# The weight stream of a transformer block, laid out in HBM by groups of eight partitions

## The chip, the cores and the metric

The kernel runs on the 8 cores of one Trainium2 chip, as one program with different data on each core. The metric is the time of the slowest core on the device, in microseconds (us). Three runs of the kernel before took 563.35, 564.0 and 566.95 us; the median is 564.0 us.

## The reference

One residual block over a sequence of 256 tokens with 2048 channels, in float32:

```
h = rms_norm(x, norm1_w)
p = h @ w_in                         # 2048 x 6152 columns: mLSTM heads and attention heads
hm = mlstm_chunkwise(conv+silu of q, k; v; gates)  -> per-head norm, sigmoid gate
ha = diff_attention(normed q, k; v)                -> per-head norm
x = x + concat(hm, ha) @ w_out       # 2048 x 2048
h = rms_norm(x, norm2_w)
x = x + (silu(h @ w_gate) * (h @ w_up)) @ w_down   # d_ff = 5632
```

There are far more weights than activations: every weight is read from memory once per core and used for 64 tokens (for 256 tokens where keys are formed).

## The kernel before, in words

A core owns one of four chunks of 64 tokens and one of two halves of the output columns (and of the heads). It keeps the activations in SBUF and reads its half of all weights as one stream. The stream is cut into 348 blocks of 128 partitions by 1024 floats, in the order in which TensorE uses them: attention keys and queries, mLSTM keys and queries, the output gate, attention values, part of `w_out`, mLSTM values, the rest of `w_out`, eleven slices of gate and up weights, and `w_down`. Two blocks are a group (8 KB in each partition, 1 MiB).

SBUF has a ring of 15 groups (`ring`) and four more (`spare`), 19 MiB in all. `plan()` writes the list `TRANSFERS` ahead of time: which group or pair of groups is read by which transfer, into which slot, and after which used group (`after`). From `WIDE_FROM` on most transfers hold two groups: 16 KB in each partition, 2 MiB. There are 50 transfers of one group and 61 of two groups, and at the end five smaller ones from the array `single`, for the last four blocks.

In memory the transfers of one group lie in the array `weights` and those of two in `wide`. Both have 128 rows, one for each partition; a row holds that partition's pieces of all transfers, one behind the other, and 1024 floats (`PITCH`) at its end. A piece is thus 8 or 16 KB that lie together, and the next partition's piece of the same transfer is a whole row further on.

All of these transfers are issued by SyncE (SP) from one queue, in order: `load` waits until the slot's group has been used (`group_used`, counted by TensorE) and starts one DMA over 128 partitions. The first group is read by two DMAs of half a group (L321, L322), among the loads of the normed input (`x_win`) and the constants. TensorE waits for a group's landing in `take` (a semaphore that counts to 16 for each transfer) and multiplies in `both_halves`: per block two matmuls of 512 columns over 64 of TensorE's columns each (L387). ScalarE and VectorE split the first 48 blocks' keys into high and low parts, evict results and do the softmax, the gates and the norms; `_stream` prepares the arrays on the host.

Of the kernel before, what the change touches and what calls it, by code (L numbers as in the profile page):

```python
# [28 lines left out]
P = 128  # L29
# [18 lines left out]
CH = 2 * NG  # L48
# [8 lines left out]
G_FIRST = 4  # L57
SPARE = 4
PITCH = 1024


C_MQ, C_MK, C_MV, C_MO, C_IF = 0, 512, 1024, 2048, 3072
# [28 lines left out]
def plan():  # L91


    bases = {1: list(range(RING + SPARE)), 2: list(range(0, RING - 1, 2)) + list(range(RING, RING + SPARE, 2))}
    freed = [-1] * RING + [(used_after(B_MO) - 1, used_after(B_MV))[n // 2] for n in range(SPARE)]
    uses, place, out, g = [0] * (RING + SPARE), {1: 0, 2: 0}, [], 0
    while g < GROUPS_W:
        count = 2 if WIDE_FROM <= g and g + 2 <= WIDE_TO else 1
        options = [(max(freed[n:n + count]), n, count) for n in bases[count]]
        if count == 2 and RING % 2:  # L100
            options.append((freed[RING - 1], RING - 1, 1))
        after, slot, count = min(options)
        out.append(Transfer(g, count, slot, after, uses[slot], place[count]))
        uses[slot] += 1
        place[count] += 1
        freed[slot:slot + count] = [g + count - 1] * count
        g += count
    return out


TRANSFERS = plan()
# [52 lines left out]
def block_kernel(nc, x_win, consts, weights, wide, single, out):  # L164
    ctx = ExitStack()
    with ctx:
# [11 lines left out]
        s = Signals(*[ctx.enter_context(nc.semaphore(n)) for n in SIGNALS])  # L178
        x_landed = [ctx.enter_context(nc.semaphore(f"x_landed{b}")) for b in range(4)]
        w_landed = [ctx.enter_context(nc.semaphore(f"w_landed{r}")) for r in range(RING + SPARE)]  # L180
# [107 lines left out]
        def slots(n, count):  # L288

            return ring[:, n:n + count] if n < RING else spare[:, n - RING:n - RING + count]  # L290

        def slot(g):

            return slots(AT[g].slot + g - AT[g].group, 1)[:, 0]

        def landed(g):

            return w_landed[AT[g].slot], 16 * (AT[g].uses + 1)

        def load(sp, t):  # L300

            if t.after >= 0:
                sp.wait_ge(s.group_used, t.after + 1)
            row = 2 * CH * t.count
            source = {1: weights, 2: wide}[t.count][:, row * t.place:row * (t.place + 1)]
            sp.dma_start(slots(t.slot, t.count), source.rearrange("p (g b n) -> p g b n", g=t.count, b=2)).then_inc(w_landed[t.slot], 16)

        def x_block(t, k):

# [5 lines left out]
        @block.sync  # L315
        def _(sp):

            for b in range(XB):
                sp.dma_start(xn[:, b], x_win[b]).then_inc(x_landed[b], 16)
                if b == 0:  # L320
                    sp.dma_start(slot(0)[:, 0], weights[:, 0:CH]).then_inc(s.first_landed, 16)  # L321
                    sp.dma_start(slot(0)[:, 1], weights[:, CH:2 * CH]).then_inc(landed(0)[0], 16)  # L322
                for g in range(max(1, X_GROUPS * b), X_GROUPS * (b + 1)):
                    load(sp, AT[g])
                if b == 1:
                    sp.dma_start(par[:, R_PAD:], consts[:, R_PAD:]).then_inc(s.late_landed, 16)
            for t in TRANSFERS:
                if 4 * X_GROUPS <= t.group < SINGLE // 2:
                    load(sp, t)
            for n in range(SINGLE, BLOCKS - 1):  # L330
                if n % 2 == 0:
                    sp.wait_ge(s.group_used, AT[n // 2].after + 1)
                sp.dma_start(slot(n // 2)[:, n % 2], single[n - SINGLE]).then_inc(single_landed[n - SINGLE], 16)
            for j in range(2):

                c = slice(NG * j, NG * (j + 1))
                sp.dma_start(slot(GROUPS_W - 1)[:, 1, c], single[3 + j, :, 0:NG]).then_inc(single_landed[3 + j], 16)
            for j in range(2):
                cols = slice(FS * j, FS * (j + 1))
                sp.wait_ge(s.out_ready, j + 1)  # L340
                sp.dma_start(out[:, cols], result[:, cols]).then_inc(s.out_stored, 16)
            sp.wait_ge(s.out_stored, 32)
# [803 lines left out]
def _tiles(w, rows=None):  # L1146

    t = w.reshape(-1, P, w.shape[1])
    return t if rows is None else t[rows]


def _stream(a, side):


    w_in = np.roll(a["w_in"], -CH * side, axis=0)

    def cols(c, n):
        return _tiles(w_in[:, c:c + n])

    mqk = np.concatenate([cols(C_MK, NG), cols(C_MQ, NG)], axis=2)  # L1160
    aqk = np.stack([cols(C_AK, CH).reshape(-1, 2, P, CH), cols(C_AQ, CH).reshape(-1, 2, P, CH)], axis=1).reshape(-1, P, CH)
    own_first = np.roll(a["w_out"], -CH * side, axis=1)
    w_out = _tiles(own_first, OUT_ROWS).reshape(KT, P, 2, CH).transpose(0, 2, 1, 3).reshape(-1, P, CH)
    ff = [_tiles(np.roll(a[n], -CH * side, axis=0), FF_ROWS).reshape(KT, P, 2, SLICES, FS) for n in ("w_gate", "w_up")]
    ff = np.stack(ff, axis=4).transpose(3, 0, 1, 2, 4, 5).reshape(-1, P, CH)
    down = _tiles(a["w_down"][:, CH * side:CH * (side + 1)], DOWN_ROWS)
    blocks = np.concatenate([aqk, mqk, cols(C_MO, CH), cols(C_AV, CH), w_out[:KT - LATE], cols(C_MV, CH),
                             w_out[KT - LATE:], ff, down])
    def packed(count):

        part = [blocks[2 * t.group:2 * (t.group + count)].transpose(1, 0, 2).reshape(P, -1) for t in TRANSFERS
                if t.count == count and t.group < SINGLE // 2]
        return np.concatenate(part + [np.zeros((P, PITCH), blocks.dtype)], axis=1)

    single = np.zeros((5, P, CH), blocks.dtype)
    single[:3] = blocks[SINGLE:-1]
    single[3:, :, :NG] = blocks[-1].reshape(P, 2, 2, FS).transpose(2, 0, 1, 3).reshape(2, P, NG)
    return packed(1), packed(2), single
# [46 lines left out]
```

## Time and profile before

| | |
|---|---|
| median of 3 runs | 564.0 us |
| the profiled execution's own time | 564.2 us |
| its span on the slowest core (core 7) | 562.4 us |
| spans of the 8 cores | 559.2 to 562.4 us |
| TensorE matmul, weight load: share of the span | 81%, 39% |
| VectorE, ScalarE, GpSimd | 16%, 16%, 1% |
| moved by DMA | 185.40 MB in 18023 packets, 330 GB/s mean |

The profile's page is that of the slowest core. Busy shares are means over stages that differ, so the stages are read from the row of 40 slices (14.06 us each) and from windows. The DMA share is the mean busy share of the core's 16 DMA engines, and GB/s what they moved together. A matmul's busy time is modelled, so a TensorE that shows 81% need not be at its peak.

### The profile page before, as it was taken

How to read it: one execution, taken by the hardware profiler on the slowest of the kernel's cores; microseconds unless marked ns; L12 is line 12 of the kernel's file. 1: busy time of each engine (PE TensorE's matmuls, PEld its weight loads, DVE VectorE, ACT ScalarE, POOL GpSimd, SP SyncE). 2: the span in 40 equal slices, each digit the busy share in tenths (PEclk: the TensorE clock that was granted, in tenths of full speed). 3: DMA queues.
4: the chain of work that ended last, by engine and by line, in shares of the span. 5: the costliest groups of instructions: out<-in, count | busy, mean ns of one | idle time of the engine just before them, and what ended most of it. 6: DMA issues, size and time to landing. Idle time of an engine off the chain costs nothing.

```text
span 562.4 us, 5172 instructions; the slowest of 8 cores (559.2 to 562.4 us)
## 1 busy us (share of the span) xinstructions
PE 456.6 (81%) x2240; PEld 221.8 (39%) x2240; DVE 91.2 (16%) x205; ACT 91.3 (16%) x179; POOL 4.4 (1%) x18
## 2 busy tenths in 40 slices
PE   5999999999999999796686767758767766767686
PEld 4667669984866663322121122212212211212121
DVE  3354437385031001100000000000000000000001
ACT  3265345333515210200000000000000000000000
POOL 3000000000000000000000000000000000000000
PEclk9999999999999999899888897888788899898989
DMA  8999999999999999999999999999999999999995
GB/s 232 325 337 332 314 327 336 332 340 336 326 332 341 334 332 341 334 336 337 334 345 337 329 337 333 344 336 341 340 331 345 337 348 333 339 339 344 341 336 194
DMA packets 18023, 185.40 MB, mean 330 GB/s; under 512 B 2128, under 2 KB 2512, under 8 KB 3920
## 3 DMA queue, kind: packets, MB, share of 16 engines
q1 hardware_dynamic: 17856, 185.02, 97.6%
q8 instruction: 18, 0.29, 0.2%
q10 hardware_dynamic: 144, 0.05, 0.0%
q14 instruction: 5, 0.04, 0.0%
HBM read 184.80 MB, written 0.26 MB: 329 GB/s over the span
## 4 chain that ended last, share of the span: by engine, by line
PE 65%; DMA 19%; another core or an unknown queue 11%; SPq 1%; ACT 1%; DVE 1%; issue 1%; DVEq 0%
PE bank L387 39%; DMA ring<-wide 9%; DMA ring<-single 7%; PE bank L504 5%; PE bank L516 5%; DMA ring<-weights 4%; PE bank L460 2%; PE bank L428 2%; PE bank L431 2%; PE bank L432 2%; PE bank L414 2%; PE bank L394 2%; PE bank L416 1%; PE bank L417 1%
## 5 line engine op out<-in xcount | busy, mean ns | idle before, releaser
L387 PE MATMUL bank<-ring,work 128*64 128x512 f32 x692 | 173.0, 643 | 64.2 <-DMA ring<-wide 62.7
L387 PEld LDWEIGHTS bank<-ring,work 128*64 128x64 f32 x692 | 49.4, 146 | 180.0 <-DMA ring<-wide 87.7
L387 PE MATMUL bank<-spare,work 128*64 128x512 f32 x184 | 56.9, 768 | 27.0 <-DMA spare<-wide 25.1
L842 ACT ACTIVATE work<-bank 128x256 f32<-128x256 f32 x11 | 4.2, 384 | 258.9 <-PE bank L387 258.9
L387 PEld LDWEIGHTS bank<-spare,work 128*64 128x64 f32 x184 | 15.2, 173 | 65.4 <-issue 31.9
L897 DVE TENSOR_TENSOR w_lo<-ring,w_hi 128x1024 fp32r<-128x1024 f32 (+1 forms) x32 | 30.4, 955 | 37.1 <-ACT w_hi L708 36.9
L1133 DVE TENSOR_TENSOR work<-work,bank 128x256 f32<-128x256 f32 x11 | 4.6, 421 | 174.1 <-ACT work L842 174.1
L708 ACT ACTIVATE w_hi<-ring 128x1024 fp32r<-128x1024 f32 (+1 forms) x32 | 26.4, 840 | 29.0 <-PE bank L432 18.5
L387 PE MATMUL bank<-ring,taps 128*64 128x512 f32 x128 | 29.7, 600 | 0.0
L504 PE MATMUL bank<-pt,xn 128*128 128x256 f32 x128 | 28.7, 382 | 0.0
L428 PE MATMUL bank<-w_hi,ht_hi 128*128 128x512 f32 x64 | 26.1, 408 | 1.4 <-DVE w_lo L897 1.4
L516 PE MATMUL bank<-ring,work 128*64 128x256 f32 x240 | 26.7, 380 | 0.0
L504 PEld LDWEIGHTS bank<-pt,xn 128*128 128x128 f32 x128 | 24.0, 190 | 5.9 <-issue 2.8
L432 PE MATMUL bank<-w_lo,ht_hi 128*128 128x512 f32 x64 | 25.1, 392 | 0.0
L431 PE MATMUL bank<-w_hi,ht_lo 128*128 128x512 f32 x64 | 25.1, 392 | 0.0
L387 PE MATMUL bank<-ring,heads 128*64 128x512 f32 x96 | 21.3, 593 | 0.0
L516 PEld LDWEIGHTS bank<-ring,work 128*64 128x64 f32 x240 | 17.0, 137 | 9.1 <-issue 0.8
L414 PE MATMUL bank<-ht_hi,w_hi 128*128 128x256 f32 x64 | 19.4, 303 | 0.1
L1126 DVE COPY work<-bank 128x256 f32<-128x256 f32 x11 | 4.7, 424 | 91.4 <-PE bank L394 91.4
L417 PE MATMUL bank<-ht_hi,w_lo 128*128 128x256 f32 x64 | 18.1, 282 | 0.0
L416 PE MATMUL bank<-ht_lo,w_hi 128*128 128x256 f32 x64 | 18.1, 282 | 0.0
L802 ACT ACTIVATE work<-bank,par 128x256 f32<-128x256 f32 x32 | 13.4, 470 | 27.3 <-PE bank L504 27.3
(194 smaller groups left out, 312.4 us busy)
## 6 DMA issues: line engine op xcount, KB each, us to landing
ring<-wide SPq DMA_DIRECT2D x48, 2048.0 KB, 53.6
ring<-weights SPq DMA_DIRECT2D x47, 1024.0 KB, 31.6
spare<-wide SPq DMA_DIRECT2D x13, 2048.0 KB, 51.7
xn<-x_win SPq DMA_DIRECT2D x4, 512.0 KB, 15.0
spare<-weights SPq DMA_DIRECT2D x2, 1024.0 KB, 48.5
ring<-single SPq DMA_DIRECT2D x3, 512.0 KB, 41.9
ring<-weights SPq DMA_DIRECT2D x2, 512.0 KB, 8.3
ring<-single SPq DMA_DIRECT2D x2, 256.0 KB, 33.3
```

The costliest lines, as they stand in the source:

```text
L387: mm = pe.matmul(dst[halves[h], :], lhs, w[:, NG * h:NG * (h + 1)], start=first, stop=last, skip_group_check=True)
L414: pe.matmul(dst, w_hi[:, c], ht_hi[:, k, :], start=k == 0 and b % 2 == 0, stop=False, skip_group_check=True)
L416: pe.matmul(dst, w_hi[:, c], ht_lo[:, k, :], start=False, stop=False, skip_group_check=True)
L417: mm = pe.matmul(dst, w_lo[:, c], ht_hi[:, k, :], start=False, stop=k == KT - 1, skip_group_check=True)
L428: mm = pe.matmul(dst[:], ht_hi[:, k, own_t], w_hi[:, c], start=k == 0, stop=False)
L431: pe.matmul(dst[:], ht_lo[:, k, own_t], w_hi[:, c], start=False, stop=False)
L432: mm = pe.matmul(dst[:], ht_hi[:, k, own_t], w_lo[:, c], start=False, stop=k == KT - 1)
L504: mm = pe.matmul(bank[2 + i % 2][:, SEQ * j:SEQ * (j + 1)], x_block(t, k), pt[:, t, SEQ * kind:SEQ * (kind + 1)], start=j == 0 and t == 0, ...
L516: mm = pe.matmul(dst[halves[h], DV * j:DV * (j + 1)], gs[kind][:, k, o:o + T], w[:, NG * h + DV * j:NG * h + DV * (j + 1)], start=k == 0 a ...
L708: act.activation(w_hi[:, at:at + cols], slot(g)[:, block % 2, 0:cols], ACT.Copy).then_inc(s.hi_done, 1)
L802: a = act.activation(gs[kind][:, k, :], bank[2 + i % 2][:, SEQ * j:SEQ * (j + 1)], ACT.Copy, scale=par[:, R_N1 + k:R_N1 + k + 1])
L897: dve.tensor_tensor(w_lo[:, at:at + cols], slot(block // 2)[:, block % 2, 0:cols], w_hi[:, at:at + cols].bitcast(F32), ALU.subtract).then_ ...
```

## The change

The constant `ROWS = 8` is new. `weights` and `wide` now have 16 rows (regions) in place of 128. Region c holds the pieces of partitions 8c to 8c+7: first the eight pieces of the first transfer, one behind the other (64 KB for one group, 128 KB for two), then those of the next transfer, and so on, with 1024 floats at the end of the region. `rows_of` gives the source of a DMA as 16 regions by 8 pieces by the piece's floats; the destination is the same slot of the ring, given as 128 partitions by the piece's floats. The two half DMAs of the first group read the first and the second half of each piece. The number of transfers, their sizes, slots, waits and order stay as they were, and so do `x_win`, `consts` and `single`.

```
+ROWS = 8
...
+        def rows_of(region, row, place):
+
+            return region[:, ROWS * row * place:ROWS * row * (place + 1)].rearrange("c (j n) -> c j n", j=ROWS)
+
         def load(sp, t):
 
             if t.after >= 0:
                 sp.wait_ge(s.group_used, t.after + 1)
-            row = 2 * CH * t.count
-            source = {1: weights, 2: wide}[t.count][:, row * t.place:row * (t.place + 1)]
-            sp.dma_start(slots(t.slot, t.count), source.rearrange("p (g b n) -> p g b n", g=t.count, b=2)).then_inc(w_landed[t.slot], 16)
+            source = rows_of({1: weights, 2: wide}[t.count], 2 * CH * t.count, t.place)
+            sp.dma_start(slots(t.slot, t.count).rearrange("p g b n -> p (g b n)"), source).then_inc(w_landed[t.slot], 16)
...
-                    sp.dma_start(slot(0)[:, 0], weights[:, 0:CH]).then_inc(s.first_landed, 16)
-                    sp.dma_start(slot(0)[:, 1], weights[:, CH:2 * CH]).then_inc(landed(0)[0], 16)
+                    sp.dma_start(slot(0)[:, 0], rows_of(weights, 2 * CH, 0)[:, :, 0:CH]).then_inc(s.first_landed, 16)
+                    sp.dma_start(slot(0)[:, 1], rows_of(weights, 2 * CH, 0)[:, :, CH:2 * CH]).then_inc(landed(0)[0], 16)
...
-        part = [blocks[2 * t.group:2 * (t.group + count)].transpose(1, 0, 2).reshape(P, -1) for t in TRANSFERS
+        part = [blocks[2 * t.group:2 * (t.group + count)].transpose(1, 0, 2).reshape(P // ROWS, -1) for t in TRANSFERS
                 if t.count == count and t.group < SINGLE // 2]
-        return np.concatenate(part + [np.zeros((P, PITCH), blocks.dtype)], axis=1)
+        return np.concatenate(part + [np.zeros((P // ROWS, PITCH), blocks.dtype)], axis=1)
```

## Rows read from the trace of the kernel before

**Rows 1.** The page's 40 slices: TensorE busy tenths, DMA busy tenths, GB/s.

```profile
PE   5999999999999999796686767758767766767686
...
DMA  8999999999999999999999999999999999999995
GB/s 232 325 337 332 314 327 336 332 340 336 326 332 341 334 332 341 334 336 337 334 345 337 329 337 333 344 336 341 340 331 345 337 348 333 339 339 344 341 336 194
```

**Rows 2.** Windows of core 7: stretch, busy times, PEclk, DMA share, GB/s.

```profile
30.00:120.00 90.00, 89.51 (x566) 72.42 (x567) 46.43 (x95) 41.82 (x77) 0.00 (x0) 1.00 0.99 332
...
240.00:540.00 300.00, 211.80 (x820) 60.99 (x814) 9.30 (x22) 4.23 (x11) 0.00 (x0) 0.90 0.99 338
```

**Rows 3.** Chain that ended last, 240 to 345 us: start, duration, what.

```profile
292.71 3.65 PE bank L387 x16
296.37 2.54 another core or an unknown queue
298.91 0.04 issue
298.95 3.65 PE bank L387 x16
302.61 2.55 another core or an unknown queue
...
318.21 5.37 PE bank L387 x16
```

**Rows 4.** Who waited for whom, all engines: total us, times, longest us.

```profile
PE bank L387 <- DMA ring<-wide: 62.7, 31, 2.9
...
PE bank L387 <- DMA spare<-wide: 25.1, 9, 4.0
```

**Rows 5.** The page's DMA queues: packets, MB, share of 16 engines.

```profile
q1 hardware_dynamic: 17856, 185.02, 97.6%
```

**Rows 6.** The page's DMA issues: count, KB each, us from issue to landing.

```profile
ring<-wide SPq DMA_DIRECT2D x48, 2048.0 KB, 53.6
ring<-weights SPq DMA_DIRECT2D x47, 1024.0 KB, 31.6
spare<-wide SPq DMA_DIRECT2D x13, 2048.0 KB, 51.7
...
spare<-weights SPq DMA_DIRECT2D x2, 1024.0 KB, 48.5
...
ring<-weights SPq DMA_DIRECT2D x2, 512.0 KB, 8.3
```

**Rows 7.** DMA issues of the stretch from 150 to 180 us, same columns.

```profile
ring<-wide SPq DMA_DIRECT2D x4, 2048.0 KB, 17.9
```

**Rows 8.** Line 306, all issues of `load` for wide transfers: ns min/median/max.

```profile
L306 SPq DMA_DIRECT2D ring<-wide x48: 327/328/3532, 130.2 to 485.8; - x48
```

**Rows 9.** What SP's queue waited for: total us, times, longest us.

```profile
SPq L306 <- PE bank L387: 294.8, 67, 12.9
```

**Rows 10.** Windows in which the streams of cores 2, 3 and 5 run out.

```profile
core 2: us, PE busy (x) PEld busy (x) DVE busy (x) ACT busy (x) POOL busy (x), PEclk, DMA share, GB/s
...
553.00:556.00 3.00, 3.00 (x14) 0.79 (x10) 0.00 (x0) 0.00 (x0) 0.00 (x0) 0.81 0.53 203
...
core 3: us, PE busy (x) PEld busy (x) DVE busy (x) ACT busy (x) POOL busy (x), PEclk, DMA share, GB/s
...
553.00:556.00 3.00, 3.00 (x14) 0.85 (x12) 0.00 (x0) 0.00 (x0) 0.00 (x0) 0.81 0.40 154
...
core 5: us, PE busy (x) PEld busy (x) DVE busy (x) ACT busy (x) POOL busy (x), PEclk, DMA share, GB/s
552.00:556.00 4.00, 4.00 (x16) 1.11 (x14) 0.00 (x0) 0.00 (x0) 0.00 (x0) 0.81 0.44 169
```

## The prediction, made before the changed kernel ran

> **What bounds the kernel now.** I read the 40 slices first [rows 1]. The DMA engines are busy for 90% or more of every slice from the second to the last but one, at 314 to 348 GB/s, while TensorE falls to six or seven tenths from the seventeenth slice on. The windows say the same in two stages [rows 2]: from 30 to 120 us TensorE is busy for 89.51 of 90 us and the DMA share is 0.99 at 332 GB/s; from 240 to 540 us TensorE is busy for 211.80 of 300 us and the DMA share is again 0.99, at 338 GB/s. Third, the chain that ended last shows the later stage's beat [rows 3]: 3.65 us of matmuls, 2.55 us of pause, again and again. The pauses are put down to an unknown queue there, but the table of waits names them: TensorE waits 62.7 us in 31 waits for wide transfers into the ring and 25.1 us in 9 for those into the spare slots [rows 4]. A beat is 6.2 us, and 2 MiB (2.097 MB) at 338 GB/s is 6.2 us. So the weight stream is the bound, and the kernel's time is its bytes by its rate. One queue holds nearly all of it, at 97.6% of 16 engines over the span [rows 5]. SP isn't the limit: an issue takes 328 ns [rows 8], and SP itself waits 294.8 us for slots to come free [rows 9], with transfers that land 53.6 us after their issue queued ahead [rows 6].
>
> **What the change touches.** All DMAs from `weights` and `wide` [rows 6]: 61 of 2048 KB, 49 of 1024 KB and the two halves of 512 KB, 176128 KB or 180.36 MB. Bytes, slots, order and waits stay. No instruction of TensorE, VectorE or ScalarE is added or removed. SP issues as many DMAs as before; if a source of three dimensions cost several times 328 ns to issue, 111 such issues would still lie in SP's waits and behind a queue that is 50 us deep, so I cost that at nothing. That cover would be gone only at the first two half DMAs, where it is under 2 us.
>
> The base of the sum: 180.36 MB at 336 GB/s (332 and 338 weighted by the two windows) is 536.8 us. The span is 562.4 us, so 25.6 us are not this stream (the inputs, the constants, the small last transfers, the head and the tail). The profiled execution took 564.2 us, 1.8 us over its span and 0.2 us over the median of the runs. So **time = 27.4 us + 180.36 MB / rate**, and the change is a question of the rate alone. If the rate falls, TensorE's lead in the first 210 us goes first: wide transfers issued between 150 and 180 us land after 17.9 us [rows 7], some 6 MB of lead, which a stream slower by a quarter uses up within 80 us. From there the stream sets the end in every stage; the granted clock doesn't matter, since even the slow beat of 5.37 us of matmuls [rows 3] is shorter than 6.2 us.
>
> **Reading.** What the edit is about is the read side: one piece of 8 or 16 KB lies alone today; afterwards 64 or 128 KB lie together. How much a longer run gives can be bounded by the two sizes of today: the window with 8 KB pieces moves 332 GB/s, the one with 16 KB pieces 338 [rows 2], so doubling the run gave 1.8%, part of which may be the other work beside it. Upper end: the best slice, 348 GB/s [rows 1], held throughout. Lower end: nothing. Value taken: 338 to 343, under 2%.
>
> **Writing, and who writes where.** The other half of the edit is in the shapes. Today the outermost dimension is 128 on both sides. Afterwards it is 16 regions on the source and 128 partitions on the destination. [...] If two engines' shares now lead through the same way into SBUF for part of their rows, each of the two gets half of it there. The price from rows: when streams run out and the memory is no longer crowded, an engine moves 203/(16 x 0.53) = 23.9, 154/(16 x 0.40) = 24.1 and 169/(16 x 0.44) = 24.0 GB/s [rows 10]; in the long stage it is 338/(16 x 0.99) = 21.3 [rows 2]. So an engine by itself can do 24, and two that meet get 12 each if a way is no wider than that. With x the share of bytes that meet, the core's rate is 16 x 24 / (1+x) = 384/(1+x) GB/s. Lower end of the cost: x = 0, or ways that are wide enough, nothing. Upper end: x = 1, all pairs in step: 192 GB/s, 939 + 27 = 967 us. [...] Chance lags give x = 1/2, and the worst pair sets the pace, so I take x a little over that, 0.55: 248 GB/s, 728 + 27 = **755 us**. Own range, from x = 0.3 (295 GB/s) to x = 0.8 (213 GB/s): 638 to 873 us.
>
> [...]
>
> **The rivals.** *Faster, by longer runs:* shares of the engines stay harmless and the memory likes 64 KB runs. For it: 332 against 338 GB/s, and that the engines in the tail do 24 where they do 21.3 in the crowd, so the memory side is what holds them. Against it: the first number is small, and both sizes already are long. Price: 343 to 348 GB/s, 553 to 546 us; I take 551. *No change:* the runs don't matter, or the meeting is too little to show. It is hidden as long as 384/(1+x) is above 338, up to x = 0.14; that is the point from which the meeting decides. Here too belongs that the queue deals a transfer out in the same shares and packets as now, and the change doesn't do what it says. For it: the DMA share is 0.99 at either run length. Price: 564 us. *Slower for another reason*, shares of one engine lying in one part of memory at the same time as those of its neighbours: the regions keep the 1024 floats of padding between them, as the rows do now, so I give it no case of its own.
>
> **Chances.** The gain has a ceiling of 3% in these rows, the loss one of 70%. That the new shares meet has 0.64: the split into regions follows from the shapes, and a stream that is the bound at 0.99 has nowhere to hide it. No change has 0.16, faster 0.20. The three are also those of slower by over 1%, within 1%, and faster by over 1%, which is about what a measurement of this kernel can tell from no change. The predicted time is 755 us. The range goes from 550 us, which takes in no change and half of the faster case, to 872 us; above it lies a tenth of the slow case. What is left out is under 2 in 10.
>
> **What would show it.** If the shares meet: the DMA share stays near 0.99 while GB/s falls to about 248, from the first slices on, evenly; landing of wide transfers goes from 53.6 us to some 53.6 x 338/248 = 73 us; the beat goes from 6.2 to 8.5 us, with 3.65 us of matmuls and 4.8 us of pause; TensorE waits in the first 210 us as well. If longer runs help: GB/s of 341 or more in each long window at the same share. [...] The forecast is wrong if the stream holds 331 GB/s or more between 240 and 540 us; then either the shares are dealt out as today or the ways into SBUF are wide enough for two.

## The result, and the profile after

The changed kernel takes 827.5 us (median of 10 runs, 816.6 to 834.9) against 564.2 us before (10 runs). The ratio is 1.466, with a 95% interval from 1.460 to 1.472. The profiled execution took 827.1 us. It is slower, as forecast, inside the range (550 to 872 us) and inside the slow case's own range (638 to 873 us), 72 us above the predicted 755 us.

The page's 40 slices of the changed kernel's slowest core (20.6 us each), to be read beside [rows 1]:

```profile
PE   6789999796955566665556566565556656664565
...
DMA  8999999999999999999999999999999999999997
GB/s 211 237 235 239 239 241 237 238 241 222 220 218 220 220 225 218 222 222 228 224 223 222 220 228 220 223 218 226 218 220 220 223 219 222 218 221 227 220 228 211
DMA packets 18023, 185.40 MB, mean 225 GB/s; under 512 B 2128, under 2 KB 2512, under 8 KB 3920
```

The DMA engines are as busy as before, in as many packets of the same sizes, and move a third less. There are two levels: 235 to 241 GB/s from the second slice to the ninth, while the pieces are 8 KB, and 218 to 228 GB/s from the tenth on, with 16 KB pieces, until the last.

The spans of the cores differ now by 88 us, where they differed by 3 us:

```profile
core 0: 736.9 us, clock 0.867
core 1: 825.4 us, clock 0.810
...
core 7: 799.4 us, clock 0.829
```

Windows of core 1 and of core 0, with the columns of [rows 2] (busy times of PE, PEld, DVE, ACT, POOL; PEclk, DMA share, GB/s):

```profile
core 1: us, PE busy (x) PEld busy (x) DVE busy (x) ACT busy (x) POOL busy (x), PEclk, DMA share, GB/s
30.00:120.00 90.00, 86.22 (x507) 67.61 (x505) 42.39 (x83) 40.20 (x73) 0.00 (x0) 0.98 1.02 238
240.00:780.00 540.00, 323.46 (x988) 94.83 (x988) 14.16 (x35) 10.17 (x24) 0.00 (x0) 0.75 1.01 222
...
core 0: us, PE busy (x) PEld busy (x) DVE busy (x) ACT busy (x) POOL busy (x), PEclk, DMA share, GB/s
...
240.00:400.00 160.00, 94.05 (x336) 32.77 (x338) 6.11 (x16) 6.72 (x15) 0.00 (x0) 0.79 1.01 233
400.00:720.00 320.00, 198.83 (x718) 56.07 (x718) 8.04 (x19) 3.46 (x9) 0.00 (x0) 0.86 1.00 285
...
560.00:640.00 80.00, 53.61 (x224) 15.64 (x220) 2.96 (x7) 1.16 (x3) 0.00 (x0) 0.94 1.01 351
```

An engine of core 1 moves 222/16 = 13.9 GB/s in the long stage, where it moved 338/16 = 21.1 [rows 2]. Core 0 runs the same program and passes to 285 GB/s in the mean after 400 us, and to 351 GB/s from 560 to 640 us, while the other seven cores stay at 220 to 229 there. So an engine isn't slow by itself on the new shapes. That the rate differs between cores, and changes on one core in the middle of a uniform stage, also speaks against a cause that lies in the layout alone, as every core runs the same program on arrays of the same shape.

The chain of waits and the waits of core 1, which answer to [rows 3] and [rows 4], and the issues, which answer to [rows 6] and [rows 8]:

```profile
428.94 5.35 PE bank L391 x16
434.29 4.03 another core or an unknown queue
438.32 0.04 issue
```

```profile
PE bank L391 <- DMA ring<-wide: 152.1, 41, 5.5
...
PE bank L391 <- DMA spare<-wide: 60.8, 12, 7.3
```

```profile
ring<-wide SPq DMA_DIRECT2D x48, 2048.0 KB, 83.9
```

```profile
L310 SPq DMA_DIRECT2D ring<-wide x48: 536/537/8117, 147.1 to 714.1; - x48
```

The beat is 9.4 us where it was 6.2 us, and 2.097 MB at 222 GB/s is 9.4 us. TensorE's matmuls take 5.35 us of a beat instead of 3.65, at a granted clock of 0.75 in this stage against 0.90 [rows 2]; it still waits 4.0 us in each, so that costs nothing. An issue takes SP 537 ns instead of 328 ns, behind 84 us of queued transfers, and costs nothing either.

### The profile page after: what moved, and what is told of

The parts are those of the page before. It is cut to its first block, busy times and chain, and to the rows that moved or that the text cites. A ratio compares the mean times of both kernels' runs of the same rounds, so it can differ in the third digit from the quotient of the medians.

```text
span 825.4 us, 5172 instructions; the slowest of 8 cores (736.9 to 825.4 us)
## 1 busy us (share of the span) xinstructions
PE 556.3 (67%) x2240; PEld 248.3 (30%) x2240; DVE 91.2 (11%) x205; ACT 91.4 (11%) x179; POOL 4.4 (1%) x18
## 2 busy tenths in 40 slices
DMA packets 18023, 185.40 MB, mean 225 GB/s; under 512 B 2128, under 2 KB 2512, under 8 KB 3920
## 4 chain that ended last, share of the span: by engine, by line
PE 58%; another core or an unknown queue 29%; DMA 10%; SPq 1%; issue 1%; DVE 0%; ACT 0%; DVEq 0%
PE bank L391 42%; DMA ring<-weights 10%; PE bank L520 4%; PE bank L508 4%; PE bank L432 1%; PE bank L398 1%; PE bank L435 1%; PE bank L436 1%; PE bank L464 1%; PE bank L418 0%; SPq L310 0%; PE bank L421 0%; PE bank L420 0%; SPq L323 0%
## 5 line engine op out<-in xcount | busy, mean ns | idle before, releaser
L391 PE MATMUL bank<-ring,work 128*64 128x512 f32 x692 | 232.9, 831 | 142.7 <-DMA ring<-wide 140.9
L391 PEld LDWEIGHTS bank<-ring,work 128*64 128x64 f32 x692 | 62.8, 188 | 304.1 <-DMA ring<-wide 163.1
L391 PE MATMUL bank<-spare,work 128*64 128x512 f32 x184 | 67.2, 889 | 53.6 <-DMA spare<-wide 49.9
L391 PEld LDWEIGHTS bank<-spare,work 128*64 128x64 f32 x184 | 17.1, 195 | 99.1 <-DMA spare<-wide 50.7
L520 PE MATMUL bank<-ring,work 128*64 128x256 f32 x240 | 33.4, 439 | 16.2 <-DMA ring<-wide 16.2
L391 PE MATMUL bank<-ring,taps 128*64 128x512 f32 x128 | 32.8, 642 | 6.1 <-DMA ring<-weights 6.1
L391 PE MATMUL bank<-ring,heads 128*64 128x512 f32 x96 | 27.1, 718 | 11.3 <-DMA ring<-wide 11.3
L520 PEld LDWEIGHTS bank<-ring,work 128*64 128x64 f32 x240 | 20.4, 159 | 28.2 <-issue 22.8
L391 PE MATMUL bank<-spare,heads 128*64 128x512 f32 x32 | 11.0, 835 | 10.9 <-DMA spare<-wide 10.9
## 6 DMA issues: line engine op xcount, KB each, us to landing
ring<-wide SPq DMA_DIRECT2D x48, 2048.0 KB, 83.9
```

What stands on the lines that cost most here:

```text
L391: mm = pe.matmul(dst[halves[h], :], lhs, w[:, NG * h:NG * (h + 1)], start=first, stop=last, skip_group_check=True)
L520: mm = pe.matmul(dst[halves[h], DV * j:DV * (j + 1)], gs[kind][:, k, o:o + T], w[:, NG * h + DV * j:NG * h + DV * (j + 1)], start=k == 0 a ...
```

## The experiments

Theory W is the prediction's conjecture: with 16 against 128 the shares of two engines (partners) lead through the same way into SBUF, and while they meet there each gets half of it. Theory R says that it is the long runs, read side by side, that cost. No trace shows which engine writes which partitions, or what way it takes, so W is judged by rates alone. In the kernels that come out slow the cores differ and so do the runs; for these I give the median and the range in place of a ratio.

**e1_tiles** has long runs and the old shapes:

```
+            source = {1: weights, 2: wide}[t.count][t.place]
-        return np.concatenate(part + [np.zeros((P, PITCH), blocks.dtype)], axis=1)
+        return np.stack(part)
```

> Long runs with the old shapes: each transfer is one stretch of 1 or 2 MiB in memory, 128 pieces one behind the other, and source and destination are both 128 partitions, as in the kernel before. Theory W (writing: with 16 against 128 two engines' shares lead through the same way into SBUF): the shapes are the old ones, so the old rate of 331 to 338 GB/s holds or gains up to 3%: 546 to 567 us. Theory R (reading: long runs that the engines read side by side are what costs): runs are at least as long as in the changed kernel, so 750 to 830 us.

Measured: 559.6 us against 559.0 us, ratio 1.002 (0.999 to 1.005). Its windows:

```profile
30.00:120.00 90.00, 89.15 (x564) 71.96 (x563) 46.46 (x94) 41.81 (x77) 0.00 (x0) 1.00 1.00 340
240.00:540.00 300.00, 226.06 (x840) 63.87 (x838) 9.30 (x22) 4.22 (x11) 0.00 (x0) 0.85 1.00 343
```

**e2_shape_only** has the old short runs and the new shapes; the 128 rows lie as before, with 1024 floats after every eighth, so that the source can't be taken as 128 even steps:

```
+            rows = region[:, :region.shape[1] - PITCH].rearrange("c (j n) -> c j n", j=ROWS)
+            return rows[:, :, row * place:row * (place + 1)]
```

> The new shapes with the old short runs: the rows of the 128 partitions lie as in the kernel before (a piece of 8 or 16 KB alone, the next partition's piece a whole row further on), with padding after every eighth row, and the source is given as 16 regions by 8 pieces against 128 partitions. Theory W: 800 to 835 us, at 221 to 239 GB/s, as in the changed kernel. Theory R: runs are short again, 560 to 570 us.

Measured: 823.8 us (811.5 to 826.3, 4 runs). The windows of its slowest core:

```profile
30.00:120.00 90.00, 84.42 (x511) 66.36 (x510) 43.43 (x84) 40.84 (x74) 0.00 (x0) 1.00 1.02 230
240.00:540.00 300.00, 175.45 (x574) 55.15 (x576) 9.08 (x23) 7.87 (x18) 0.00 (x0) 0.77 1.01 226
```

With the two kernels these make a table of two by two. Old shapes with short or long runs: 559 and 560 us. New shapes with short or long runs: 824 and 827 us (the 827 beside a kernel before of 564 us, the others beside 559 us). The whole loss goes with the shapes, and the layout in memory is worth nothing that can be measured. R has fallen, and with it, as far as these layouts show, any cause that lies in the addresses that are read.

**r4_regions_of_4** sets `ROWS = 4`: 32 regions of four pieces.

> ROWS = 4 in place of 8: 32 regions of four partitions' pieces, runs of 32 and 64 KB. Theory W: what counts is how 32 regions are dealt out. [...] Theory R: runs half as long as in the changed kernel, so a time between the two kernels, 650 to 800 us.

Measured: 561.5 us against 559.0, ratio 1.005 (1.002 to 1.007). So 32 regions against 128 partitions keep the old rate, and it isn't the third dimension of the source as such that costs. W can take this only as shares that don't meet; no trace shows how the 32 regions are dealt out. Its windows:

```profile
30.00:120.00 90.00, 89.68 (x567) 72.59 (x568) 46.43 (x95) 41.82 (x77) 0.00 (x0) 1.00 1.00 338
240.00:540.00 300.00, 231.45 (x872) 68.66 (x870) 11.76 (x27) 7.76 (x18) 0.00 (x0) 0.87 1.00 342
```

**e3_halves** leaves the old memory and issues each transfer as two DMAs of 64 partitions:

```
+            for part in (slice(0, P // 2), slice(P // 2, P)):
+                sp.dma_start(slots(t.slot, t.count)[part], source[part]).then_inc(w_landed[t.slot], 16)
```

> The memory of the kernel before, untouched; each transfer after the first is issued as two DMAs, of partitions 0 to 63 and of 64 to 127. [...] Theory R: every piece is read from where it was read before, 564 to 575 us.

Measured: 804 us (748 to 841, 5 runs); cores of one execution lay between 656.6 and 745.9 us. In the long stage they ran at 232 to 318 GB/s; the slowest:

```profile
240.00:540.00 300.00, 180.49 (x574) 54.12 (x576) 9.92 (x25) 8.27 (x19) 0.00 (x0) 0.77 1.01 232
```

Every piece is read from its old place, and the kernel is slow: R's 564 to 575 us are missed by far. More DMAs by themselves don't do that: four for each transfer, over all 128 partitions, cost 4.8% (e8 below). So it is the partitions of a DMA that matter.

**e5_lower_half** reads 64 of the 128 partitions only, from a slot's second use on, and measures the rate into these:

```
+            part = slice(0, P // 2 if t.uses else P)
+            sp.dma_start(slots(t.slot, t.count)[part], source[part]).then_inc(w_landed[t.slot], 16)
```

> The width of the ways by itself: the kernel before, memory and shapes untouched, but from a slot's second use on only partitions 0 to 63 are read; partitions 64 to 127 keep what the slot's first use left there, so the result isn't the reference's. 100 MB in place of 180 MB. [...] If ways aren't what limits: half the bytes come at 270 GB/s or more, TensorE sets the pace (3.65 us a transfer), DMA share well under 1; 400 to 440 us.

Measured: 494 us (one run) with 105.7 MB in place of 185.4 MB. The page's slices (12.3 us each) show the rate fall when the slots' first use is over, at busy DMA engines:

```profile
DMA  7999999994793979899999999999999999999995
GB/s 217 340 340 335 305 209 206 203 206 95 236 206 73 213 172 213 245 211 204 209 208 204 209 206 204 206 210 203 204 209 208 200 212 206 204 203 211 206 210 227
```

From 250 us on, after a stage in which TensorE sets the pace, the stream is the bound again:

```profile
250.00:300.00 50.00, 47.14 (x218) 15.30 (x216) 2.96 (x7) 1.53 (x4) 0.00 (x0) 1.00 1.01 207
300.00:350.00 50.00, 37.95 (x168) 11.06 (x168) 2.12 (x5) 0.77 (x2) 0.00 (x0) 1.00 1.01 208
350.00:400.00 50.00, 41.11 (x162) 12.05 (x160) 2.11 (x5) 1.15 (x3) 0.00 (x0) 0.89 1.01 206
```

The rate is 206 to 208 GB/s and steady, with the DMA share at 1.01: 64 partitions take 207 GB/s, with pieces of 8 KB (203 to 209 in the sixth to the ninth slice) as with 16 KB. The branch in which ways aren't the limit had 270 GB/s or more and 400 to 440 us, and has fallen. An engine moves 207/16 = 12.9 GB/s. By W two engines would always meet here, which no run shows; all eight cores end within 5 us of each other (487.4 to 492.4 us), which fits a meeting that isn't left to chance.

**e6_lag32** and **e7_lag64** try to set engines apart by an offset, once, at the start, by two small DMAs over 4 and over 12 partitions with 8 KB (e6, `m` is 1) or 16 KB (e7, `m` is 2) in each. If they hold some engines back against others, which is the author's assumption, partners by W meet less from then on:

```
+            for engines in (4, 12):
+                n = 2 * CH * m
+                at = ring[0:engines, ...]
+                sp.dma_start(at.rearrange("p g b n -> p (g b n)"), weights[0:engines, 0:n]).then_inc(s.lagged, 16)
```

> The changed kernel with two small DMAs added once, about 10 us after the start: 4 partitions by 8 KB and 12 partitions by 8 KB, whose data are overwritten by the stream. [...] From 30 to 120 us 300 to 340 GB/s instead of 239; from 240 to 540 us 260 to 300 instead of 221, unless the offset wanders; 600 to 680 us. Theory S (or offsets that don't last): 221 to 239 GB/s in both, 800 to 840 us.

> [...] Theory W with offsets: the other way round: 215 to 245 GB/s from 30 to 120 us, 290 to 340 GB/s in the stage of wide transfers; 600 to 680 us. Theory S (or offsets that don't last): 221 to 239 GB/s in both, 800 to 840 us.

Measured: 818 us (816 and 820) and 828 us (821 and 836). The rows of e6's slowest core are 231 and 226 GB/s, those of e7's 227 and 221, not the 300 to 340 GB/s in the first stage (e6) or the 290 to 340 in the long one (e7) that an offset was to give. Of e7's eight cores one, core 7, ended after 676.0 us:

```profile
core 7: us, PE busy (x) PEld busy (x) DVE busy (x) ACT busy (x) POOL busy (x), PEclk, DMA share, GB/s
...
400.00:600.00 200.00, 156.03 (x522) 42.46 (x520) 6.77 (x16) 3.07 (x8) 0.00 (x0) 0.76 1.01 349
```

So the same program with the same shapes can run at 349 GB/s for 200 us on one core, more than the 338 of the kernel before [rows 2], while core 6 stays at 221. Core 0 of the changed kernel does this without the added DMAs (351 GB/s, above), so it doesn't take them. It fits partners that meet only some of the time. The forecasts with an offset missed, and the times are those of the branch in which offsets don't last (800 to 840 us). But no trace shows which engines the added DMAs held back, or whether they set any offset at all, so the two runs say nothing for or against one.

**e4_quarters**, **e9_halves_of_rows** and **e10_eighths** cut each transfer into 4, 2 or 8 DMAs by columns, to see whether the rate goes with the length of the rows (the lines are those of e4); **e8_old_quarters** is the control with the old shapes.

```
+            target, n = slots(t.slot, t.count).rearrange("p g b n -> p (g b n)"), CH * t.count // 2
+            for q in range(4):
+                sp.dma_start(target[:, n * q:n * (q + 1)], source[:, :, n * q:n * (q + 1)]).then_inc(w_landed[t.slot], 16)
```

> The changed kernel with each transfer (after the first) issued as four DMAs of a quarter of every piece: 2 or 4 KB rows in place of 8 or 16 KB, same memory, same 16 regions. [...] Theory S: partners meet all the time for a reason that has nothing to do with rows (their ways are simply half as many): 221 to 239 GB/s as in the changed kernel, 800 to 840 us.

> The control for the quarters: the kernel before, memory and shapes untouched (128 against 128), each transfer after the first as four DMAs of a quarter of every piece, so rows of 2 and 4 KB. Theory W: no two engines meet, so short rows by themselves do little: 315 to 338 GB/s, 563 to 600 us. If instead short rows set the 272 to 290 GB/s that the changed kernel with quarters moved: 650 to 720 us.

> The changed kernel with two DMAs of half of every piece per transfer: rows of 4 and 8 KB. Theory W with row length: the long stage now has the 8 KB rows with which the changed kernel moved about 239 GB/s in its first stage, against 222 with 16 KB and 272 to 290 with 4 KB: 235 to 260 GB/s, 740 to 800 us. If the row length doesn't matter, but only that there are four DMAs: no order to expect, 690 to 830 us.

> The changed kernel with eight DMAs of an eighth of every piece per transfer: rows of 1 and 2 KB. Theory W with row length: partners meet by chance only, for one half of the bytes, and no less: 280 to 300 GB/s, 650 to 690 us. If rows this short let partners slip past each other without waiting: 310 to 338 GB/s, 565 to 610 us. If 888 DMAs with their fixed costs count: 720 us or more.

Measured: quarters 726 us (687 to 737), halves 724 us (703 to 761), eighths 731 us (725 to 735), and the control 585.2 us, 1.048 times the kernel before (1.045 to 1.051). The long stage of each, 240 to 540 us, on its slowest core: halves, quarters, eighths, and last the control:

```profile
240.00:540.00 300.00, 177.04 (x586) 51.62 (x588) 10.34 (x26) 8.66 (x20) 0.00 (x0) 0.80 1.02 242
```

```profile
240.00:540.00 300.00, 180.02 (x610) 51.02 (x610) 9.07 (x20) 6.21 (x14) 0.00 (x0) 0.82 1.03 253
```

```profile
30.00:120.00 90.00, 78.27 (x439) 60.11 (x436) 38.70 (x76) 36.01 (x63) 0.00 (x0) 0.96 0.75 205
240.00:540.00 300.00, 200.58 (x764) 68.00 (x760) 10.76 (x27) 12.02 (x28) 0.00 (x0) 0.84 1.06 278
```

```profile
240.00:540.00 300.00, 221.16 (x780) 61.89 (x778) 9.30 (x22) 4.23 (x11) 0.00 (x0) 0.82 1.00 328
```

The windows are each from one execution, the halves' from the slowest of four. In the long stage the slowest core's rate rises with shorter rows, 222, 242, 253, 278 GB/s. But the cores of one execution differ by more than these steps, and over all eight the rates from 240 to 540 us are (GB/s):

| DMAs for each transfer | rows | lowest core | median | highest core |
|---|---|---|---|---|
| 1 (changed kernel) | 16 KB | 221 | 225 | 238 |
| 2 (e9) | 8 KB | 242 | 280.5 | 319 |
| 4 (e4) | 4 KB | 253 | 276.5 | 315 |
| 8 (e10) | 2 KB | 277 | 284.5 | 297 |

The median rises once, from one DMA to two, and then stays; what shrinks from there with shorter rows is the spread. Row length alone doesn't order the rates either: rows of 8 KB move about 240 GB/s in the changed kernel's first stage (median of its cores) and 280 as halves in the long one. So these runs show that cutting a transfer by columns raises the rate, and don't show that it is the length of the rows that counts. (For the quarters two of the expectations count on 272 to 290 GB/s; over the eight cores it is 253 to 315.)

As times, only the control came out as W expected (585 us in 563 to 600 us). The quarters' 726 us is below Theory S's 800 to 840 us, and their 253 to 315 GB/s are above its 221 to 239, so S has fallen; by W the author had counted on less time than that, from a width of the way that no run shows. The halves' 724 us is below 740 to 800 us and inside the 690 to 830 us that were given for row length not mattering. The eighths' 731 us is in the branch in which the number of DMAs counts (720 us or more): they lose in the first stage (205 GB/s, where the changed kernel moved 238) what they win later. The 277 to 297 GB/s of the long stage are near W's 280 to 300, which is the one half of the bytes by a wider way than was measured: with the 24 GB/s of [rows 10] one half gives 384/1.5 = 256. In the first stage the DMA share is 0.75, as SP can't keep 16 engines busy: an issue takes 583 ns at the median, and 128 KB in 583 ns are 225 GB/s at most.

```profile
L312 SPq DMA_DIRECT2D ring<-weights x376: 536/583/2262, 2.5 to 704.4; - x188
```

The control shows that a quarter of the row length, with four times as many DMAs, costs little by itself: 328 GB/s in the long stage, and 308 from 30 to 120 us:

```profile
30.00:120.00 90.00, 88.68 (x561) 71.53 (x559) 46.55 (x92) 41.90 (x77) 0.00 (x0) 1.00 1.00 308
```

## Why the prediction was right, and where it was off

*The bound.* Right: all of the loss is the rate of the weight stream, and nothing on the side of TensorE or SP came to the path. The sum holds backwards: 827.1 us less the 27.4 us that aren't this stream leaves 180.36 MB at 225.5 GB/s, and the page shows 218 to 241.

*Reading.* The rate of longer runs was put at under 2% more; e1 shows no gain (1.002), and it shows it without the other half of the edit. The 1.8% between the two windows before [rows 2] was not a matter of the run's length alone: in e1, where each transfer is one long stretch, the windows still differ a little (340 and 343 GB/s). Both are above those of [rows 2], but the kernel before was also faster beside e1 (559.0 us) than in its trace, so that is no gain.

*Writing, and who writes where.* The conjecture agrees with the runs as far as they reach: e1, e2 and r4 show that it is the shapes, e3 and e5 that it is the partitions of the destination, and core 0's 351 GB/s that the new shapes are slow only some of the time. That two engines meet in one way is still a conjecture, and no run shows that the regions are split among the engines, on which the 0.64 for shares that meet leaned: the runs show rates by shapes and by partitions, and not who writes where. The term that was mis-sized is x, the share of bytes that meet. An engine alone does 24 GB/s [rows 10]; if the 207/16 = 12.9 of e5 are those of one that always meets, with an engine's rate r the share is, as an estimate, x = (1/r - 1/24) / (1/12.9 - 1/24). For the changed kernel's core 1 this is 0.72 from 30 to 120 us (r = 238/16) and 0.85 in the long stage (r = 222/16), where I had put 0.55 in both. That 0.55 was chance lags, one half, and a little for the worst pair; no run shows the lags of the engines or which pair sets the pace, so x is here a reading of rates and not a count of meetings. That 755 us came within 72 us is in part luck: x was a guess between 0 and 1. For the median core in the long stage the formula gives 0.83 with whole transfers and 0.41 to 0.45 with cut ones (225, and 276.5 to 284.5 GB/s). So something near the one half that I took comes out when a transfer is cut into two or more DMAs, and by the same formula whole transfers meet more than that. The half of 24 that I gave to each of two that meet, 12 GB/s, is near the 12.9 of e5. Why the rate of whole transfers lies so near the lowest is not settled.

*The rivals.* Faster by longer runs is refuted by e1 and r4, which have the long runs and no loss elsewhere. That the change wouldn't reach the hardware is refuted too: the packets are the same, 18023 of the same sizes, and yet they move a third slower (225 GB/s in the mean, against 330).

*The signs.* The DMA share stayed near 1, landing went from 53.6 to 83.9 us (73 forecast), the beat to 9.4 us (8.5 forecast), and TensorE waits in the first 210 us as well (6.1 us for `weights` and 7.4 us for a wide transfer into a spare slot, where it had waited for neither). "Evenly" was wrong: the stage with 8 KB pieces is 7% faster than the one with 16 KB, and cores differ by 88 us. TensorE's matmuls did not stay at 3.65 us in a beat but took 5.35 us, at a granted clock of 0.75 in that stage; as forecast, the clock didn't matter. One reading of the prediction was the wrong way round: transfers that land 17.9 us after their issue [rows 7] have some 6 MB on the way (17.9 us at 338 GB/s), so of the 19 MiB in SBUF the lead was the other 14 MB or so, and not the 6 MB. Nothing in the sum hung on it.

## What to carry to other kernels

The shape of a DMA's source can decide the rate at which its destination is written, with bytes, packets and layout unchanged (e2). If a source with its own outer dimension is wanted, measure that dimension against 128 on both sides (here 32 regions of four keep the rate, at a ratio of 1.005, and 16 regions of eight don't, at 1.466), and look at GB/s at an unchanged DMA share: here the share went from 0.99 to 1.01 while the rate fell from 338 to 222 GB/s, so the engines moved less while busy, and were not idle. Laying pieces of 8 and 16 KB together gained nothing here (ratio 1.002).

## What the runs showed of the hardware that was not expected

Cores that run the same program on equal shapes can differ by up to 167 us (653.8 to 820.6 us in one run of the changed kernel), and a core can pass from 233 to 285 GB/s in the middle of a uniform stage. One core can stream at 349 or 351 GB/s while most others stay near 220 to 230, more than the 337 to 345 of the long stages in which all cores stream alike (the kernel before, e1 and r4). An issue of a wide transfer took SP 537 ns with the source of three dimensions (535 ns in r4) and 328 ns with that of the kernel before. With the old shapes, quarters of each transfer cost 4.8%: rows of 2 KB move 308 GB/s against 332 in the first stage, rows of 4 KB 328 against 338 in the long one [rows 2].
